# Eight-core encoder step: bias rows by one product, the mix in another bank, loads in parts, and a new order for the end

**Profiler page.** How to read it: one execution, slowest core, us unless ns; L and a number is a source line. 1 busy time by engine, 2 the same in 40 slices (tenths; PEclk the granted TensorE clock), 3 DMA queues, 4 the chain that set the end, 5 groups by cost and what they waited for, 6 DMA issues and landing times.

```text
span 1869.2 us, 39958 instructions; the slowest of 8 cores (1846.5 to 1869.2 us)
## 1 busy us (share of the span) xinstructions
PE 1542.5 (83%) x13480; PEld 906.4 (48%) x13480; DVE 917.5 (49%) x1891; ACT 899.6 (48%) x1850; POOL 587.5 (31%) x800
## 2 busy tenths in 40 slices
PE   3356888599999878899999855799999899999963
PEld 2233555366666545566666545344444444444421
DVE  1054565355554566656555431145364553636545
ACT  0133445366767544566676641336355353544532
POOL 2064455344443554554544360001001010011010
PEclk9678999799999999999999967899999899999986
DMA  8926112721212121122121044545545464554531
GB/s 152 172 39 89 60 35 77 136 69 36 69 35 69 35 69 54 50 69 69 35 69 36 35 117 81 122 118 154 138 133 156 122 175 118 144 158 134 142 117 60
DMA packets 130546, 175.02 MB, mean 94 GB/s; under 512 B 35118, under 2 KB 95198, under 8 KB 130346
## 3 DMA queue, kind: packets, MB, share of 16 engines
q1 hardware_dynamic: 107306, 133.45, 24.8%
q0 software_dynamic: 23040, 39.01, 11.2%
HBM read 133.71 MB, written 60.79 MB: 104 GB/s over the span
## 4 chain that ended last, share of the span: by engine, by line
PE 55%; DVE 11%; DMA 9%; issue 9%; POOL 6%; ACT 6%; SPq 2%; DVEq 1%; ACTq 0%; POOLq 0%
PE pS L781 6%; PE pA L769 6%; PE pS L769 6%; PE pB L769 6%; PE pO L743 4%; PE pB L648 4%; PE pA L648 4%; PE pM L812 4%; DMA vo<-T 3%; PE pT L812 3%; PE pA L755 3%; PE pS L722 2%; PE pB L665 2%; ACT PT L889 2%; PE pA L665 2%
## 5 line engine op out<-in xcount | busy, mean ns | idle before, releaser
L889 ACT ACTIVATE PT<-pS 128x512 bf16<-128x512 f32 (+2 forms) x390 | 214.2, 573 | 108.3 <-PE pS L722 107.9
L648 PE MATMUL pB<-w,xnT 128*128 128x512 bf16 x760 | 179.9, 379 | 4.5 <-ACT T L871 4.4
L755 PE MATMUL pA<-wo,oT 128*128 128x512 bf16 x512 | 125.0, 388 | 61.7 <-DVE SGA L1031 44.0
L743 PE MATMUL pO<-VA,PT 128*128 128x130 bf16 x2176 | 148.4, 223 | 11.2 <-DVE T L1085 7.5
L1327 POOL TENSOR_SCALAR stt<-stt 128x1 f32<-128x1 f32 (+1 forms) x33 | 6.2, 187 | 451.4 <-ACT junk L952 451.4
L889 ACT ACTIVATE PT<-pM 128x512 bf16<-128x512 f32 (+1 forms) x194 | 111.5, 575 | 74.2 <-PE pM L722 74.1
L743 PEld LDWEIGHTS pO<-VA,PT 128*128 128x128 bf16 x2176 | 137.4, 100 | 15.3 <-issue 11.7
L781 PE MATMUL pS<-U,cw 128*32 128x512 bf16 (+3 forms) x2560 | 127.2, 340 | 20.2 <-DMA U<-u_scr 20.2
L722 PE MATMUL pS<-qT,KT 128*128 128x256 bf16 x726 | 133.8, 278 | 8.2 <-ACT PT L889 8.0
L648 PE MATMUL pA<-w,xnT 128*128 128x512 bf16 x520 | 124.3, 382 | 3.9 <-DVE xg L1101 1.8
L921 ACT ACTIVATE SG<-pS 128x512 bf16<-128x512 f32 (+2 forms) x72 | 39.5, 548 | 164.0 <-PE pS L769 158.1
(11 more groups left out here) (196 smaller groups left out, 3148.4 us busy)
## 6 DMA issues: line engine op xcount, KB each, us to landing
U<-u_scr SPq DMA_DIRECT2D x224, 135.0 KB, 3.1
x_scr<-xg SPq DMA_DIRECT2D x33, 512.0 KB, 2.6
x1n<-x_scr SPq DMA_DIRECT2D x33, 512.0 KB, 5.0
xg<-x SPq DMA_DIRECT2D x32, 512.0 KB, 3.7
xt<-x_scr POOLq DMA_DIRECT2D x32, 512.0 KB, 6.5
y<-xt SPq DMA_DIRECT2D x32, 512.0 KB, 4.0
ko<-T SPq DMA_DIRECT2D x32, 256.0 KB, 4.1
vo<-T SPq DMA_DIRECT2D x32, 256.0 KB, 4.2
```

The costliest lines, as they stand in the source:

```text
L648: mm = pe.matmul(bank[b][:, :], input_of(piece[1])[:, dt, :], w0[:, j, dt, :], start=dt == 0, stop=dt == 7)
L743: mm = pe.matmul(bank[b][0:w, c * 130 : (c + 1) * 130], PT[:, p, k, o : o + w], values[:, key_slot(n, j), x, :], start=q == 0 and k == 0 a ...
L755: mm = pe.matmul(bank[b][:, :], oT[:, et, :], wo0[:, x, et, :], start=et == 0, stop=et == 7)
L889: act.activation(out=PT[:, p % NPT, k, 0:e], in_=bank[b][:, 0:e], func=AF.Exp, scale=0.125).then_inc(out[b], 1)
```

**Starting point.**

- three runs, us: 1991.5, 1870.24, 1877.96 (median 1877.96)
- profiled execution, us: 1870.77; span 1869.2, cores 1846.5 to 1869.2
- TensorE / VectorE / ScalarE / GpSimd busy, us: 1542.5 / 917.5 / 899.6 / 587.5
- TensorE busy 0 to 94 / 94 to 200: 33.0 / 66.2
- TensorE busy 200 to 1050 (850 us): 746.5
- TensorE busy 1050 to 1200 (150 us): 93.0
- TensorE busy 1200 to 1800 (600 us): 573.8
- TensorE busy 1800 to 1870: 30.1
- DMA share, 0 to 47 / 47 to 94: 0.80 / 0.98

**Computes.**

```python
# layer 0: attention with relative bias (A) beside a gated MLP (B), one input and one output projection
z = rmsnorm(x) @ w_in0                       # 1024 -> 7 x 512: q, k, v, g_a, u_b, v_b, g_b
s = q @ k.T / 8 + rel_bias[bucket(kpos - qpos)], masked by chunks of 64
o = (softmax(s1) - lam * softmax(s2)) @ v    # 4 heads, two maps each
out_a = rmsnorm(o) * 0.8 * silu(g_a)
zv = layernorm(gelu(v_b)); mix = tril(w_s) @ zv + b_s   # inside 128 rows
out_b = gelu(u_b) * mix * silu(g_b)
x = x + concat(out_a, out_b) @ w_out0
# layer 1: convolution module
a, b, g = split(rmsnorm(x) @ w_in1)          # 1024 -> 3 x 1024
c = depthwise_conv31(a * sigmoid(b)) + b_dw
c = silu(layernorm(c)) * silu(g)             # the layer norm is over 1024 channels
y = rmsnorm(x + c @ w_out1)
```

**Change tried.** The bias table is made from four rows of 384 sums, read back at once as shifted rows, and turned by one product with a reversed identity; before, each head's rows were repeated over 128 partitions, written out and read back along the diagonal behind the stores of k and v. The second tile's k and v have buffers of their own. The loads of cached rows and of layer 1's weights are cut up and spread over tiles. G3 stands ahead of G2c and O, and the mix G4 uses the bank of the transposes. FINb is four fused operations, POST one operation shorter. The last tile's list is reordered. At the end the last convolutions come ahead of the output tiles of the group before; the last group's norm runs in two halves of columns, the subtraction of the mean on GpSimd; the final scaling (TFb) stands one output tile later.

```diff
-            beside.extend([("G2c", n + 1, 0), ("G1b", n + 1, 0)])
+            beside.extend([("G3", n + 1, 0), ("G2c", n + 1, 0), ("G1b", n + 1, 0)])
...
-            beside.extend([("G2d", n + 1, 0), ("G3", n + 1, 0)])
+            beside.append(("G2d", n + 1, 0))
...
-            beside.append(("CACHE", 0, 0))
+            beside.append(("VONES", 0, 0))
+        if n < SAMPLE - 1:
+            beside.extend(("CACHE", n, k) for k in range(3) if 3 * n + k < 8)
...
-        if n == SAMPLE + 3:
-            beside.append(("W1", 0, 0))
+        if SAMPLE + 3 <= n < SAMPLE + 9:
+            beside.append(("W1", n - SAMPLE - 3, 0))
         if n == NT - 1:
-            beside.extend([("PREP", 0, 0), ("N1L", 0, 0), ("N1L", 0, 1), ("CW", 0, 0), ("N1", 0, 0), ...
+            beside = [("PREP", 0, 0), ("N1L", 0, 0), ("N1L", 0, 1), ("POST", n - 1, 3), ("FIN", n - 1, 0), ("FINb", n - 1, 0)]
+            beside.extend([("CW", 0, 0), ("N1", 0, 0), ("N1L", 1, 0), ("N1", 0, 1), ("N1L", 1, 1), ("OT", n - 1, 0), ("G4", n, 0), ("G4b", n, 0)])
+            beside.extend([("NB", 0, 0), ("W1B", 0, 0), ("CW", 0, 1), ("N1", 1, 0), ("N1L", 1, 2), ("NB", 0, 1), ("O", n - 1, 0), ...
...
+    def tail(tails):
+        if tails:
+            out.append(tails.pop(0))
+            _, g, (i, j) = out[-1]
+            if j == 0 and scaled_later:
+                out.append(scaled_later.pop(0))
+            if j == 1:
+                out.append(("TF", g, i))
+                scaled_later.append(("TFb", g, i))
...
+    e, p = NG - 1, NG - 2
+    out.extend([("CV", e, 5), ("ST", e, 4), ("P2C", p, 7), ("P2B", p, 6), ("P2B", p, 7), ("CV", e, 6), ("ST", e, 5), ("XT", p, 1), ("XT", p, 2), ("CV", e, 7), ("ST", e, 6)])
+    tails = [("TL", p, (i, j)) for i in range(len(tiles_of(p))) for j in range(2)]
+    tail(tails)
+    out.extend([("ST", e, 7), ("P2S", e, 0)])
...
+    for part in range(2):
+        out.append(("P2R", e, part))
+        chain = []
+        for x in range(10):
+            chain.extend([(k, e, 8 * part + x - back) for k, back in (("P2A", 0), ("P2C", 1), ("P2B", 2)) if 0 <= x - back < 8])
+        for m, piece in enumerate(chain):
+            out.append(piece)
+            if m % 3 == 2:
+                tail(tails)
+            if part == 0 and m in (11, 17):
+                out.append(("XT", e, m // 6 - 1))
+        while tails:
+            tail(tails)
+        if part == 0:
+            out.extend([("XT", e, 2), scaled_later.pop(0), ("XT", e, 3)])
+        tails = [("TL", e, (2 * part + i, j)) for i in range(2) for j in range(2)]
...
-        if kind in ("A0b", "OT", "NB"):
+        if kind in ("A0b", "OT", "NB", "G4"):
             use(piece, "pT")
...
+    def columns(g, part):
+        return slice(256 * part, 256 * part + 256) if g == NG - 1 else slice(0, tokens_of(g))
+    def kv_slot(kind, n):
+        return (0 if kind == "K" else 1) + (5 if n == 1 else 0)
...
-                if n == 1:
-                    at.wait_ge(k_kept if kind == "K" else v_kept, 16)
-                    at.wait_ge(k_bf if kind == "K" else v_bf, 1)
-                else:
+                if n > 1:
                     at.wait_ge(zu_ready, n)
...
+            elif kind == "SETN":
+                at.wait_ge(bias_prep, 4)
+                for k in range(2):
+                    b = uses[(*piece, k)][0]
+                    pe.matmul(bank[b][:, :], flipb[:, :], nearb[:, k, :, :], start=True, stop=True).then_inc(full[b], 1)
...
-                sp.dma_start(out=gd_d.ap().rearrange("h p e -> p h e"), in_=gds[:, :, :]).then_inc(gd_out, 16)
-            elif kind == "SETN":
+                at.wait_ge(*copied(*piece))
+                sp.dma_start(out=gd_d.ap(), in_=gds[:, :]).then_inc(gd_out, 16)
                 at.wait_ge(gd_out, 16)
-                for h in range(4):
-                    for k, first in enumerate((127, 255)):
-                        sp.dma_start(out=near[:, 2 * h + k, :], in_=bass.AP(gd_d, h * 128 * 384 + first, [[383, 128], [1, 128]])).then_inc(near_in, 16)
+                for k in range(2):
+                    sp.dma_start(out=near[:, k, :, :], in_=bass.AP(gd_d, 128 * k, [[1, 128], [384, 4], [1, 128]])).then_inc(near_in, 16)
```

More of the change, by code:

```diff
@@ L208, in work_order @@
     out.extend([("POST", last, 3), ("FIN", last, 0)])
-    closing = {0: [("ONES", 0, 0)], 1: [("FINb", last, 0)], 3: [("OT", last, 0)], 4: [("O", last, 0), ("O", last, 1), ("WO1", 0, 0)], 6: [("PASS2", 0, 0)]}
+    closing = {0: [("ONES", 0, 0)], 1: [("FINb", last, 0)], 3: [("OT", last, 0)], 4: [("O", last, 0), ("O", last, 1), ("WO1", 0, 0)], 6: [("PASS2", 0, 0), ("WO1", 1, 0)], 8: [("WO1", 2, 0)], 9: [("WO1", 3, 0)]}
     late = {
[1 row of a table removed]
[1 row of a table added]
         5: [("P2A", 2), ("P2C", 1), ("P2B", 0), ("P2A", 3), ("P2C", 2), ("P2B", 1)],
@@ L220, in work_order @@
     steps = [(g, c) for g in range(NG) for c in range(8)]
-    for s in range(len(steps) + 18):
-        g, c = s // 8, s % 8
+    scaled_later = []
+    def tail(tails):
[7 more added lines that the diff above has]
+                scaled_later.append(("TFb", g, i))
+    for s, (g, c) in enumerate(steps):
         norms, tails = [], []
@@ L250, in work_order @@
         if c != 7:
[L251 to L260, removed]
+            tail(tails)
+        out.append(("PG", g, c))
+        if 0 < g < NG - 1:
+            if 4 <= c < 4 + len(tiles_of(g + 1)):
+                out.append(("NB", g + 1, c - 4))
+            if 2 <= c < 2 + len(tiles_of(g + 1)):
+                out.append(("N1", g + 1, c - 2))
+            if c < len(tiles_of(g + 1)):
+                out.append(("N1L", g + 1, c))
         out.extend(norms[half:])
-        tail()
-        if 3 <= s < len(steps) + 3:
+        tail(tails)
+        if s >= 3:
             out.append(("CV", *steps[s - 3]))
-        if 4 <= s < len(steps) + 4:
+        if s >= 4:
             out.append(("ST", *steps[s - 4]))
@@ L269, in work_order @@
         while tails:
-            tail()
-        if c == 7 and s < len(steps) and ends_sequence(g):
+            tail(tails)
+        if c == 7 and ends_sequence(g) and g < NG - 1:
             out.extend([("TRU", g, 0), ("TRU", g, 1)])
+    e, p = NG - 1, NG - 2
+    out.extend([("CV", e, 5), ("ST", e, 4), ("P2C", p, 7), ("P2B", p, 6), ("P2B", p, 7), ("CV", e, 6), ("ST", e, 5), ("XT", p, 1), ("XT", p, 2), ("CV", e, 7), ("ST", e, 6)])
+    tails = [("TL", p, (i, j)) for i in range(len(tiles_of(p))) for j in range(2)]
+    tail(tails)
+    out.extend([("ST", e, 7), ("P2S", e, 0)])
+    tail(tails)
+    out.extend([("TRU", e, 0), ("XT", p, 3), ("TRU", e, 1)])
+    tail(tails)
+    for part in range(2):
[6 more added lines that the diff above has]
+            if m % 3 == 2:
+                tail(tails)
+            if part == 0 and m in (11, 17):
+                out.append(("XT", e, m // 6 - 1))
+        while tails:
+            tail(tails)
+        if part == 0:
+            out.extend([("XT", e, 2), scaled_later.pop(0), ("XT", e, 3)])
+        tails = [("TL", e, (2 * part + i, j)) for i in range(2) for j in range(2)]
+    while tails:
+        tail(tails)
+    out.extend(scaled_later)
     return out
@@ L320, in count_uses @@
         elif kind == "SETB":
-            for h, b in enumerate(("pS0", "pS1", "pM", "pO1")):
-                use((*piece, h), b)
+            use(piece, "pO1")
         elif kind == "SETW":
             use(piece, "pO0")
+        elif kind == "SETN":
+            for k, b in enumerate(("pS0", "pS1")):
+                use((*piece, k), b)
         elif kind == "QK":
@@ L557, in build_program @@
     q_zero = sem("q_zero")
-    rb_diff, bias_lhs, bias_ready = (sem(n) for n in ("rb_diff", "bias_lhs", "bias_ready"))
+    bias_prep, bias_ready = sem("bias_prep"), sem("bias_ready")
     scales, lam_prod, lam_exp, lam_ready = (sem(n) for n in ("scales", "lam_prod", "lam_exp", "lam_ready"))
@@ L679, in tensor_program @@
             elif kind == "SETB":
-                at.wait_ge(bias_lhs, 4)
-                for h in range(4):
-                    b = uses[(*piece, h)][0]
-                    pe.matmul(bank[b][:, 0:384], lhb[:, h, :], oh[:, :], start=True, stop=True).then_inc(full[b], 1)
+                at.wait_ge(bias_prep, 2)
+                pe.matmul(bank["pO1"][0:4, 0:384], rb8[:, :], oh[:, :], start=True, stop=True).then_inc(full["pO1"], 1)
+            elif kind == "SETN":
+                at.wait_ge(bias_prep, 4)
+                for k in range(2):
+                    b = uses[(*piece, k)][0]
+                    pe.matmul(bank[b][:, :], flipb[:, :], nearb[:, k, :, :], start=True, stop=True).then_inc(full[b], 1)
             elif kind == "SETW":
@@ L705, in tensor_program @@
                 at.wait_ge(*copied("Q", n, 0))
-                at.wait_ge(bias_ready, 16)
+                at.wait_ge(bias_ready, 2)
                 if n == SAMPLE:
+                    at.wait_ge(*copied("SETN", 0, 0, 0))
+                    at.wait_ge(*copied("SETN", 0, 0, 1))
```

(114 more changed lines are left out.)

79 lines of the change are left out of this document (38 added, 41 removed), and 2 rows, old and new, of the table late.

**Outcome.** Change in run time: +1.6%.

The changed kernel takes 1903.95 us (median of 4 runs, 1901.13 to 1906.49); against the kernel before the ratio is 1.0164, 95% interval 1.0138 to 1.0191. It is slower by 1.6%, clear of the noise but within 2%, where 1796 us (1768 to 1828) was forecast. Ratios, and the times of the experiments, leave out runs in which the cores of one die ran slower at a lower granted clock.

The account below looks back on a forecast made before the run. Steady stretches were taken as TensorE-bound, thin ones as paced by a chain of waits. Terms 17 + 9 + 13 + 15 + 12 + 22 = 88 us, less 13 for other waits, from 1871 gave 1796 us, range 1768 to 1828.

Parts of the forecast that it names:

- The start: First tiles: second tile's k and v waits, first tile's stores and bias rows leave the chain; about 17 us come back.
- the cached rows' stall: Start: the store at 133 us, 18.7 us behind the cached rows' load, should shrink by half, 9 us.
- The steady tiles: Output projection waits 38.9 us for G0's bank; G3 in between gives it one more projection's time, 15 us gained.
- rival on the slow side: ScalarE stalls 2 us per tile at earlier G3, 60 us; GpSimd slows end's norm by 15; about 1880 us; slower 0.03.
- Layer 1's weights in sixths: Where layer 1's weights load, a 17.9 us stall; loads in sixths should leave a few us, 13 us gained.
- The change of passes: Between passes, TensorE busy 93 of 150 us; earlier loads of layer 1's rows give about 12 us.
- The end: Last sums some 15 us sooner, output tiles fill the norm, halves let two last tiles start ahead; net 22 us.

**Why the prediction was wrong.**

**The main cause is the new place of G3 in the list, through VectorE's order.** G3 is one of the next tile's gate projections; it ends with a product on VectorE (SGB). In the changed kernel that product stands ahead of the sums of the layer norm (G2c), and it needs ScalarE's tanh, which needs a buffer that GpSimd has not yet read. VectorE idles 1.94 us at it, and the first sum starts 6.2 us behind the product of the gate G0 instead of 2.6. What VectorE does behind that norm for TensorE's next projection K, its input xnT, comes 1.3 us late; TensorE idles 3.9 us ahead of K, its granted clock falls to 0.50, and K takes 3.57 us instead of 1.95. A light tile (17 to 24) then takes 30.2 us instead of 27.3.

With G3 alone put back the changed kernel took 1849.3 us instead of 1904, ratio 0.9874 to the kernel before: the 55 us make the difference between slower and faster. With only that place and the mix's bank changed in the kernel before, it took 1929.7 us. With the sums merely swapped ahead of G3, the orders of TensorE, ScalarE and GpSimd untouched, it took 1870 us, and ScalarE's wait was the same 3.71 us. So VectorE's order carries 34 of the 55 us. The other 21 us belong to the place of G3 too; how they divide between ScalarE's wait and the rest is not shown.

G3 is not the whole miss. At 1849.3 us the kernel with G3 put back still lies above the range (1768 to 1828). It is 21 us faster than the kernel before by the traces, where the terms of the forecast other than G3's came to 73 (13 us were then taken back for gains that meet other waits). Most of the difference lies in the end and in the weights of layer 1, below.

The Trainium skill (Perfetto Trace Analysis, the note under "Tensor Engine Instruction") calls VectorE's execution queue strictly first in, first out. The trace agrees: in the changed kernel the sum starts at 782.60 us, behind SGB and three small steps that follow it, and with the two pieces swapped it runs 2.6 us behind G0's product.

Step by step:

- *The start, 17 us for stores and bias rows off the chain, and 9 us for the cached rows' stall.* Right in kind. Tile 1 ends 24.3 us sooner, which holds the first term and part of the second. But the stall behind the cached rows was divided, not halved: the store of v that took 18.7 us became two of 10.97 and 10.23, the second in a later tile. With G3 put back tiles 2 to 7 still took 174.7 us against 165.6, so 9 us of the gain went back there (4 by the median of the eight cores).
- *The steady tiles, 15 us, because G3 gives G0's bank time.* This step failed. The output projection's wait of 38.9 us for G0's bank did vanish, and it bought nothing. With G3 put back it is gone as well; the output projection then waits for VectorE's sums that empty its own banks instead, 54.5 us in all where the two waits before made 55.2, and tiles 17 to 24 take 27.17 us against 27.27:

```profile
PE pA L755 <- DVE xg L1101: 16.3, 20, 1.9
```

```profile
PE pA L808 <- DVE xg L1159: 30.7, 13, 3.7
...
PE pB L808 <- DVE xg L1159: 23.8, 13, 3.3
```

  (The first line is of the kernel before, 200 to 1050 us, the others of the run with G3 put back, 180 to 1030 us.) In the kernel before the chain through a light tile runs over VectorE and GpSimd from G0's product to K, and holds no product of the output projection, so that TensorE's idle time stood beside it. The prediction saw that ScalarE would meet G3 sooner and priced that into the 15; it did not ask what stands behind G3 on VectorE. Its rival on the slow side, a stall of ScalarE of 2 us per tile at the earlier G3 and 60 us in all, named the right place, and ScalarE does stall there (97.7 us in 26 waits). That its 60 us come near the 55 measured is luck in part: 34 of them go through the sums behind G3 on VectorE, which the rival did not name. The prediction gave this rival about 1880 us (its prices on top of 1796 add up to 1871), which like the measured ratio of 1.0164 lies within 2%, an outcome that had 0.09.
- *Layer 1's weights in sixths, 13 us.* Failed. ScalarE's one wait of 17.9 us for a store of v became five of up to 6.5, 18.2 us in all with G3 put back; with all six parts issued in one tile as well, the kernel took 1844.2 us instead of 1849.3 (the intervals overlap), and the first gate of pass two came 7.8 us sooner. The spread parts slow SyncE's store of x in six tiles, and the store of v is issued behind it. The Trainium skill (DMA: Bandwidth & Descriptors, "Issuing engines are not separate DMA queues") says that transfers started from different engines run on the same 16 DMA engines and interleave; the trace agrees: beside GpSimd's loads SyncE's stores of x took 7.7 to 11.0 us, where their median over the run with G3 put back is 2.6.
- *The change of passes, 12 us.* Right in size at its place: tile 32, with the reordered list, takes 10.6 us less. That the earlier loads of rows did it was not tested alone, and the stretch behind it, up to the last gate of pass two, takes 4.5 us more.
- *The end, 22 us.* Wrong in sign: last gate to end is 92.3 us instead of 88.1. The last sums do come sooner (15.6 us behind the last gate instead of 35), as forecast. But the norm then takes 58 us instead of 23, and of that only 11 come back behind it, where two of the four last output tiles are already done (18.5 us instead of 29.7). Its halves stand in one list with the last output tiles of the group before, and GpSimd, which now subtracts the mean, also has the final norm's small steps in that list. One turn of the loop, in the chain of the changed kernel:

```profile
1842.66 0.68 DVE xt L1226
...
1845.31 0.61 DVE xt L1226
1846.18 0.89 issue
1847.08 0.20 ACT junk L1007
...
1847.48 0.20 POOL stt L1397
...
1848.34 0.69 POOL t L1379
...
1849.79 0.68 DVE xt L1226
```

  VectorE's sum of an output tile, ScalarE's square, GpSimd's two steps, and only then GpSimd's next subtraction and VectorE's next sum: 7.1 us a turn. The chain passes five times through such a square. The wait for a store between the halves that the prediction gave 6 us is there, 6.3 us, but this loop was not in it:

```profile
POOL xt L1389 <- DMA y<-xt: 6.3, 1, 6.3
```

  With the subtraction back on VectorE the stretch took 79.1 us, and the kernel 1896 us, so the loop over GpSimd costs 13 us of it. That leaves a gain of 9 us where 22 were forecast. What holds the rest is open; in that run VectorE was busy for 35.6 of the 44 us of the last norm, so its list of half-width steps and output sums is the likely place.

In all, 75 us of gain were forecast. The terms that came true in place (start, change of passes) are 24 + 11, of which 9 and 4.5 went back behind them, and G3's place took 52 us in layer 0 (the first gate of pass two at 1151.8 us, and at 1099.4 with G3 put back).

**What to carry to other kernels.**

When a piece of work moves up in a list that several engines walk in order, look on each engine at what now stands behind it and at when its last input comes. An idle wait of the busiest engine was worth nothing here, because the chain that sets the tile's length did not go through it; ask for that chain in one tile before pricing the wait. Cutting a load into parts can move a stall without shortening it: look at every store that is issued beside the parts, and not only at the one that stood still before.

**What the runs showed of the hardware that was not expected.**

TensorE's lower clock made a small wait dear: 3.9 us of idle time ahead of K brought the granted clock to 0.50, K from 1.95 to 3.57 us and the first projection behind it, by the chain, from 1.83 to 2.50, so 2.3 us a tile were lost at the lower level, more than the 1.3 us by which xnT itself came later. Where the wait fell ahead of the output projection instead (4.92 us, with VectorE's product moved behind the norm), its eight products took 3.57 us instead of 1.89. With the sums swapped ahead of G3 a wait of 2.01 us stood there, the granted clock was 0.50 from 757 to 759 us, and they took 2.55 us.

ScalarE's switch to the square root and on to SiLU shows as two table loads of 1.28 us each in the last norm. In the kernel before the one ahead of the square root stood in the chain (at 1816.92 us); the changed kernel brings both about ahead of their use by a small activation, and neither stands in its chain.
